# Gate projection beside q, k and v: SiLU from the staging tile, turned outputs emptied by ScalarE

**Profile.** One profiled execution on the slowest core, in us unless ns is written; L12 is line 12 of the kernel. 1 busy time (PEld: TensorE's weight loads), 2 busy tenths in 40 slices (PEclk: granted clock), 3 DMA queues, 4 the chain that ended last, 5 costly groups with the idle time before them and its releaser, 6 DMA issues.

```text
span 4594.1 us, 90192 instructions; the slowest of 8 cores (4554.4 to 4594.1 us)
## 1 busy us (share of the span) xinstructions
PE 3384.0 (74%) x30024; PEld 2003.7 (44%) x30024; DVE 2333.3 (51%) x2757; ACT 2470.6 (54%) x4291; POOL 2046.2 (45%) x2727
## 2 busy tenths in 40 slices
PE   4777777777777777765877777778777777777777
PEld 2444444444444444433444444444444444444433
DVE  3334433335666666654534444433465565656556
ACT  4555555545656666554355555555455555555544
POOL 3333333215555655554334433331365565555544
PEclk8778877898878888867988888879778677777878
DMA  4311111332111101121432222233311120210122
GB/s 118 58 29 31 31 31 31 83 102 47 29 24 24 29 16 28 24 70 58 144 56 44 39 39 40 38 65 112 71 27 26 29 33 15 33 29 18 25 65 94
DMA packets 265392, 218.90 MB, mean 48 GB/s; under 512 B 74912, under 2 KB 239648, under 8 KB 264944
## 3 DMA queue, kind: packets, MB, share of 16 engines
q1 hardware_dynamic: 160688, 154.41, 10.9%
q0 software_dynamic: 104256, 58.73, 10.0%
HBM read 170.77 MB, written 101.06 MB: 59 GB/s over the span
## 4 chain that ended last, share of the span: by engine, by line
PE 43%; DVE 17%; issue 14%; ACT 11%; POOL 11%; DMA 2%; DVEq 1%; ACTq 0%; POOLq 0%; SPq 0%
PE ps L840 7%; DVE sb_Pb L1242 6%; PE ps L975 5%; PE ps L844 5%; PE ps L820 5%; ACT ps L1023 5%; POOL sb_ab L1293 5%; PE ps L833 5%; PE ps L907 4%; PE ps L963 4%; ACT sb_aTs L1031 3%; POOL sb_rq L1347 3%; PE ps L934 2%; DVE sb_Pb L1215 2%; PE ps L986 2%
## 5 line engine op out<-in xcount | busy, mean ns | idle before, releaser
L1242 DVE TENSOR_TENSOR_SCAN sb_Pb<-ps,sb_Pb,sb_cf 128x1024 f32<-128x1024 f32 (+9 forms) x816 | 1390.0, 1718 | 957.3 <-ACT ps L1023 923.9
L1293 POOL TENSOR_TENSOR sb_ab<-sb_Pb 128x1024 bf16<-128x1024 f32 (+9 forms) x816 | 1139.6, 1397 | 766.5 <-DVE sb_Pb L1242 668.3
L1031 ACT ACTIVATE sb_aTs<-ps 128x1024 bf16<-128x1024 bf16 (+8 forms) x816 | 608.2, 745 | 894.6 <-PE ps L975 892.4
L1016 ACT ACTIVATE sb_Pb<-ps,sb_cf 128x512 bf16<-128x512 f32 (+1 forms) x1024 | 638.2, 663 | 216.8 <-PE ps L907 214.7
L1023 ACT ACTIVATE ps<-ps 128x1024 f32<-128x1024 f32 (+9 forms) x816 | 624.6, 766 | 87.6 <-PE ps L967 44.4
L975 PE MATMUL ps<-sb_c,sb_ab 128*128 128x128 bf16 (+1 forms) x4624 | 455.7, 242 | 166.1 <-POOL sb_ab L1293 122.7
L840 PE MATMUL ps<-sb_wi,sb_hT 128*128 128x384 bf16 (+1 forms) x2112 | 516.0, 379 | 39.5 <-DVE sb_gT L1198 27.0
L844 PE MATMUL ps<-sb_hT,sb_wi 128*128 128x512 bf16 (+1 forms) x1728 | 466.1, 400 | 99.4 <-ACT sb_qT L1073 57.2
L907 PE MATMUL ps<-sb_V,sb_Pb 128*128 128x129 bf16 x4368 | 443.4, 244 | 71.9 <-DVE sb_Pb L1215 71.6
L963 PE MATMUL ps<-sb_kT,sb_qT 64*128 64x512 bf16 (+4 forms) x1296 | 438.6, 406 | 41.5 <-DVE sb_Pb L1242 38.0
L833 PE MATMUL ps<-sb_wi,sb_hT 128*128 128x256 bf16 (+1 forms) x2112 | 348.3, 321 | 154.2 <-DVE sb_gT L1198 123.2
(11 more groups left out here) (86 smaller groups left out, 3589.9 us busy)
## 6 DMA issues: line engine op xcount, KB each, us to landing
sb_xt<-xp SPq DMA_DIRECT2D x64, 512.0 KB, 4.3
sb_wi<-win POOLq DMA_DIRECT2D x32, 1024.0 KB, 10.0
v0p<-sb_stg SPq DMA_DIRECT2D x64, 256.0 KB, 2.3
k0p<-sb_stg SPq DMA_DIRECT2D x64, 256.0 KB, 2.3
x1p<-sb_xt SPq DMA_DIRECT2D x32, 512.0 KB, 4.8
v1p<-sb_stg SPq DMA_DIRECT2D x64, 256.0 KB, 2.4
k1p<-sb_stg SPq DMA_DIRECT2D x64, 256.0 KB, 2.8
sb_xt<-x1p SPq DMA_DIRECT2D x32, 512.0 KB, 3.4
```

Source lines behind the costliest of these rows:

```text
L1016: e.activation(out=dst, in_=src, func=AF.Exp, bias=cf[:pk, st["bcol"]:st["bcol"] + 1]).then_inc(a_exp, 1)
L1031: e.activation(out=aTs[n % 2][:pk, 0:nt, 0:nq], in_=src[:pk, 0:nt, 0:nq], func=AF.Copy).then_inc(a_at, 1)
L1242: e.tensor_tensor_scan(out=P[:, 0:w][:, ::-1], data0=z[:, ::-1], data1=cf[:nq, F_Z:F_Z + 1].to_broadcast([nq, w]), initial=P[:, w:w + 1], ...
L1293: e.tensor_tensor(out=ab[n % 3][:nq, 0:w], in0=Pb[:nq, n % 3, 1:w + 1], in1=Pb[:nq, n % 3, 0:w], op=ALU.subtract).then_inc(g_d, 1)
```

**Starting point.**

| | before |
|---|---|
| time, median of 2 runs | 4585.53 us (4576.39 to 4594.66) |
| the profiled execution, its time | 4595.64 us |
| its span (slowest core) | 4594.1 us |
| spans of the eight cores | 4554.4 to 4594.1 us |
| TensorE matmul busy | 3384.0 us (74%), 30024 instructions |
| ScalarE busy | 2470.6 us (54%) |
| VectorE busy | 2333.3 us (51%) |
| GpSimd busy | 2046.2 us (45%) |
| granted TensorE clock, this core | 0.811 of full speed |
| chain of waits | TensorE 43%, VectorE 17%, issue 14%, ScalarE 11%, GpSimd 11% |

**Reference program.**

```python
def diff_layer(x, ...):            
    h = rms_norm(x, norm_g)
    q, k, v, gate = jnp.split(h @ w_in, [D_A, 2 * D_A, 3 * D_A], axis=-1)
    q = rms_norm(q.reshape(b, s, H_A, 2, DH_A), q_norm)
    k = rms_norm(k.reshape(b, s, H_A, 2, DH_A), k_norm)
    ...                                      # two softmaxes, ALiBi, chunk-causal mask
    o = rms_norm(o, subln_g) * (1.0 - lam_init)
    y = (o.reshape(b, s, D_A).astype(x.dtype) * jax.nn.silu(gate)) @ w_out
    return x + y, k.reshape(b, s, H_A, 2 * DH_A), v

def stick_breaking_layer(x, ...):  
    h = rms_norm(x, norm_g)
    q, k, v, gate = jnp.split(h @ w_in, [D_B, 2 * D_B, 3 * D_B], axis=-1)
    ...                                      # sigmoid, reverse cumulative product, @ v
    y = (o.reshape(b, s, D_B).astype(x.dtype) * jax.nn.silu(gate)) @ w_out
    return x + y, k, v
```

**Modification.** The gate is projected in one matmul with q, k and v (512 columns a tile) in layer 0 and with k and v (384 columns) in layer 1; the separate gate filler is gone. The copies to `stg` are wider. ScalarE forms the tanh from `stg`, GpSimd multiplies and adds to give `gt`, tokens on the partitions. In layer 0 the gate is multiplied in where VectorE normalises the output (two instructions where one was); in layer 1 VectorE takes over the output's copy from ScalarE and multiplies the gate in. ScalarE empties the turned outputs. Layer 1's k and v filler comes in two halves like the others. `th` and `lamv` lie in `sqs`, so the tanh also waits for the last reduction of `sqs`, and the squares for the last `gm`.

```diff
@@ planner
-FILLS = ("qkv", "kv", "q1", "gate", "qkT", "k1T", "ckT", "op", "hT", "oT")
-ACT_EMPTIES = ("qkvev", "kvev", "q1ev", "k1Tev", "qkTev", "ckev", "hev")
-DVE_EMPTIES = ("gst", "og", "opadd")
+FILLS = ("qkvg", "kvg", "q1", "qkT", "k1T", "ckT", "op", "hT", "oT")
+ACT_EMPTIES = ("qkvgev", "kvgev", "q1ev", "k1Tev", "qkTev", "ckev", "hev", "oTev")
+DVE_EMPTIES = ("opadd",)
@@ in_proj
-            for part in range(2):
-                st = [(0, "gate", dict(v=v, bk=bk, F=fg, part=part, u=tag, need=hev, hev=hev))]
-                ...
-                    st += [(1.0, "gth", th), (2.0, "gst", gs)]
-                piece.append(dict(cost=860 * bk["nt"] // 512, stages=st))
@@ tile_pieces
+                            st += [(5.0, "gth", gth), (6.4, "gm", bk["gm"])]
...
+                            st += [(1.8, "gth", gth), (3.2, "gm", bk["gm"])]
...
-                pieces.append(dict(cost=650 if v["layer"] == 0 else 870, stages=st))
+                pieces.append(dict(cost=865 if v["layer"] == 0 else 650, stages=st))
@@ epilogue0, attn1
-                (5.2, "og", blk["og"])]
+                (5.2, "oTev", blk["og"])]
...
-   b.append(("oe", dict(u2=u, blk=blk, tail=[(1.5, "oT", blk["turned"]), (2.8, "og", blk["og"])])))
+   b.append(("oe", dict(u2=hc["u2"], blk=blk, tail=[(1.5, "oT", blk["turned"]), (2.3, "oTev", blk["og"])])))
@@ build_program
-        stg = [sb("stg%d" % i, [128, 4, 384], F32) for i in range(2)]
+        stg = [sb("stg%d" % i, [128, 4, 512], F32) for i in range(2)]
-        gT = [sb("gT%d" % i, [128, NT], BF16) for i in range(2)]
+        gt = [sb("gt%d" % i, [128, 17, 128], BF16) for i in range(2)]
-        th = sb("th", [128, 512], F32)
+        sflat = sqs[:].rearrange("p a b -> p (a b)")
+        th = sflat[:, 0:512].rearrange("p (i d) -> p i d", i=4)
@@ pe_project
-            if name == "kv":
...
             for kc_ in range(4 * it["part"], 4 * it["part"] + 4):
-                if name == "qkv":
-                    ins = e.matmul(bank[:p_, 0:384], hT[:, kc_, c0:c0 + p_], wb[:, kc_, 0:384], ...)
-                else:
-                    f0 = 0 if name == "q1" else 384
-                    ins = e.matmul(bank[:, 0:nt], wb[:, kc_, f0:f0 + 128], hT[:, kc_, t0:t0 + nt], ...)
+                if name == "q1":
+                    ins = e.matmul(bank[:, 0:nt], wb[:, kc_, 0:128], hT[:, kc_, t0:t0 + nt], ...)
+                else:
+                    c0, f0 = t0 + it["i"] * 128, (0 if name == "qkvg" else 128)
+                    ins = e.matmul(bank[:p_, 0:512 - f0], hT[:, kc_, c0:c0 + p_], wb[:, kc_, f0:512], ...)
@@ prog_act
-                elif name == "oe":
-                    ...
-                    e.activation(out=o16[qn % 2][:nq, :], in_=ps[:nq, 5, 0:128], func=AF.Copy)
@@ gth
-                    e.activation(out=th[:, :nt], in_=bank_of(it)[:, :nt], func=AF.Tanh, scale=0.5)
+                    q.wait_ge(a_m, bk["ev"]["am"] + 1)
+                    q.wait_ge(g_gm, it["n"])
+                    q.wait_ge(v_red, bk["reds"])
+                    e.activation(out=th[:p_, :nt_, :], in_=stg[bk["s"]][:p_, :nt_, f0:f0 + 128], func=AF.Tanh, scale=0.5)
@@ act_empty
-                w, p_ = (384 if name == "qkvev" else 256), bk["p"]
+                w, p_ = (512 if name == "qkvgev" else 384), bk["p"]
+                    q.wait_ge(g_gm, old["gm"]["n"] + 1)
...
+            elif name == "oTev":
+                dst, src = oT[:, u["g"], q0:q0 + nqt], bank.bitcast(BF16)[:, 0:nqt]
+                e.activation(out=dst, in_=src, func=AF.Copy, scale=sc[:, HG0:HG0 + 1])
@@ prog_dve
-                elif name == "og":
-                    e.scalar_tensor_tensor(out=oT[:, u["g"], q0:q0 + nqt], in0=bank_of(it).bitcast(BF16)[:, 0:nqt],
-                                           scalar=scal, in1=gT[u["st"]][:, q0:q0 + nqt], op0=ALU.mult, op1=ALU.mult)
+                elif name == "oe":
+                    q.wait_ge(p_av1, qt["lasthc"]["n"] + 1)
+                    q.wait_ge(g_gm, u["gm"]["n"] + 1)
+                    ...
+                    e.scalar_tensor_tensor(out=o16[qn % 2][:nq, :], in0=ps[:nq, 5, 0:128], scalar=0.5,
+                                           in1=gt[u["st"]][:nq, qt["tile"], :], op0=ALU.mult, op1=ALU.mult)
@@ dve_in_proj
-                e.scalar_tensor_tensor(out=gT[v["st"]][:, t0:t0 + nt], in0=th[:, :nt], scalar=1.0,
-                                       in1=bank_of(it)[:, :nt], op0=ALU.add, op1=ALU.mult)
@@ dve_attn0
-                e.tensor_tensor(out=on16[i2][:nq, :nm, :], in0=od[i2][:nq, :nm, :],
-                                in1=om[i2][:nq, :nm, :].to_broadcast([nq, nm, 128]), op=ALU.mult)
+                q.wait_ge(g_gm, u["gm"]["n"] + 1)
+                for m in range(nm):
+                    ins = e.scalar_tensor_tensor(out=on16[i2][:nq, m, :], in0=od[i2][:nq, m, :],
+                                                 scalar=om[i2][:nq, m, :], in1=gt[u["st"]][:nq, blk["q0"] // 128 + m, :],
+                                                 op0=ALU.mult, op1=ALU.mult)
@@ pool_in_proj
+            elif name == "gm":
+                g32 = stg[s_][:p_, :nt_, f0:f0 + 128]
+                q.wait_ge(a_th, it["n"] + 1)
+                e.tensor_tensor(out=th[:p_, :nt_, :], in0=th[:p_, :nt_, :], in1=g32, op=ALU.mult)
+                q.wait_ge(g_g1, it["n"] + 1)
+                e.tensor_tensor(out=gt[v["st"]][:p_, kt:kt + nt_, :], in0=th[:p_, :nt_, :], in1=g32, op=ALU.add)
             elif name == "sq":
                 q.wait_ge(v_red, it["n"])
+                q.wait_ge(g_gm, bk["gm"]["n"])
```

More of the change, by code:

```diff
@@ L112, in emit @@
             self.cnt["mu"] += 1
-        if name in FILLS and it.get("part", 1) == (0 if name == "kv" else 1):
+        if name in FILLS and it.get("part", 1) == 1:
             it["F"]["pm"] = self.cnt["pm"]
@@ L240, in __init__ @@
         self.sq = None
+        self.nred = 0
         self.kc = []
@@ L268, in in_proj @@
                     st = [(0, "q1", dict(v=v, bk=bk, F=fq, part=part, u=tag, need=hev, hev=hev))]
+                    v["lastmm"] = fq
                     if part == 1:
@@ L296, in tile_pieces @@
         bk["kst"] = dict(v=v, bk=bk, u=tag)
-        need = [old["vcast"], old["vst"], old["kst"]] + ([old["kcast"]] if "kcast" in old else []) if old else []
-        name = "qkv" if v["layer"] == 0 else "kv"
+        need = [old["vcast"], old["vst"], old["kst"], old["gm"]] + ([old["kcast"]] if "kcast" in old else []) if old else []
+        name = "qkvg" if v["layer"] == 0 else "kvg"
+        prior = [self.gth] if self.gth else []
+        gth = dict(v=v, bk=bk, u=tag, need=prior)
+        bk["gth"] = gth
+        bk["gm"] = self.gth = dict(v=v, bk=bk, u=tag)
+        v["gm"] = bk["gm"]
         for i in range(bk["ntile"]):
             f = dict()
-            parts = 2 if v["layer"] == 0 else 1
-            for part in range(parts):
+            if v["layer"] == 0:
+                v["lastmm"] = f
+            for part in range(2):
                 hev = [self.hev[v["si"], v["layer"], bk["t0"] // 128 + i]]
                 st = [(0, name, dict(v=v, bk=bk, i=i, F=f, part=part, u=tag, need=hev, hev=hev))]
-                if part == parts - 1:
+                if part == 1:
                     ev = dict(v=v, bk=bk, i=i, F=f, u=tag, need=need, old=old)
@@ L318, in tile_pieces @@
                         else:
+                            st += [(1.8, "gth", gth), (3.2, "gm", bk["gm"])]
+                            bk["reds"] = self.nred
                             bk["kcast"] = dict(v=v, bk=bk, u=tag)
@@ L765, in build_program @@
             sem("g_ors"), sem("v_on"))
-        p_z, a_sg, g_car, v_scan, g_d, p_at, a_at, p_av1, a_oe = (
+        p_z, a_sg, g_car, v_scan, g_d, p_at, a_at, p_av1, v_oe = (
             sem("p_z"), sem("a_sg"), sem("g_car"), sem("v_scan"), sem("g_d"), sem("p_at"), sem("a_at"),
-            sem("p_av1"), sem("a_oe"))
+            sem("p_av1"), sem("v_oe"))
         def bank_free(q, it):
@@ L791, in prog_pe @@
                     pe_attn1(e, q, name, it)
-                elif name in ("qkv", "kv", "q1", "gate", "op"):
+                elif name in ("qkvg", "kvg", "q1", "op"):
                     pe_project(e, q, name, it)
@@ L806, in pe_unit @@
                     q.wait_ge(a_at, u["start"]["aev"])
-                    q.wait_ge(a_oe, u["start"]["oe"])
+                    q.wait_ge(v_oe, u["start"]["oe"])
         def pe_project(e, q, name, it):
@@ L829, in pe_project @@
                 q.wait_ge(a_m, ev["am"] + 1)
-            if name == "kv":
[L831 to L836, removed]
             for kc_ in range(4 * it["part"], 4 * it["part"] + 4):
-                if name == "qkv":
-                    c0 = t0 + it["i"] * 128
-                    ins = e.matmul(bank[:p_, 0:384], hT[:, kc_, c0:c0 + p_], wb[:, kc_, 0:384],
+                if name == "q1":
+                    ins = e.matmul(bank[:, 0:nt], wb[:, kc_, 0:128], hT[:, kc_, t0:t0 + nt],
                                    start=(kc_ == 0), stop=(kc_ == 7))
```

(48 more changed lines are left out.)

36 lines of the change are left out of this document (12 added, 24 removed).

**Predicted.** No engine was full; TensorE, busiest at 74% of the span, led through its projection time and waits on two shared banks. 4585 - 74 - 90 + 80 gave about 4500 us, between 4390 and 4610.

**After the run.** New time over old: 1.0301, so slower.

| | before | after |
|---|---|---|
| median | 4607.52 us (10 runs) | 4734.42 us (11 runs) |
| ratio after to before | | 1.0301, 95% interval 1.0256 to 1.0345 |
| profiled execution, slowest core's span | 4594.1 us | 4731.9 us |
| TensorE busy | 3384.0 us | 3397.0 us |
| ScalarE busy | 2470.6 us | 2585.0 us |

The account below looks back on a forecast made before the run.

Parts of the forecast that it names:

- The gains of 164 us: Both layers: 74 us less TensorE busy time on projections plus 90 us of regained waits on TensorE's shared banks.
- I charge 80 us for both: GpSimd's two added passes a block (about 245 us in all) and layer 1's output copy on VectorE: 80 us lost.
- The gain of 74 us in TensorE's busy time: Projection matmuls, fewer and wider: layer 0 83 us less, layer 1 9 us more, together 74 us less.
- The gain of 90 us in the waits for the gate's bank: TensorE's 123.2 and 27.0 us waits ahead of the two tile projections: 90 of these 150 us gained.
- The danger named for layer 1: Layer 1's output copy on VectorE waits for the value product, delaying the next scan 0.6 us at 272 outputs, 163 us.
- The worst case of 4750 us: Layer 1 scan delays 163 us, GpSimd's work 80 us, waits not regained: about 4750 us; slower by over 2% had chance 0.09.
- the 4540 us given for a saving in layer 0 alone: Only layer 0 saves and the waits are refilled: some 4540 us.

**Why the prediction was wrong.**

The prediction was 4500 us, between 4390 and 4610; the kernel took 4734.42 us, ratio 1.0301.

**The main cause of the loss is the SiLU's two GpSimd passes over the staging tile.** With only them replaced by one VectorE instruction the changed kernel took 4578.66 us, ratio 0.9973, so they are worth 1.0301 / 0.9973, 3.3% or some 150 us. Put alone into the kernel before, two such passes gave 4763.25 us, ratio 1.039. A GpSimd power that lasts as long but touches 13 elements gave 4663.34 us, ratio 1.0154. So part of the cost is time in GpSimd's queue: 62 us in layer 1, where the differences of each strip wait in that queue (TensorE waited 157.1 us for them instead of 122.7). The other part, some 100 us, all in layer 0, is that VectorE and the passes wait for each other. A VectorE multiply with both inputs in the on-chip memory SBUF that begins during a pass ends 0.55 us after the pass does, whatever was left of it. The two multiplies that normalise q and k took 1416 and 1557 ns beside the passes, against 716 and 684 beside the power.

**Two steps of the prediction's sum failed, both by size and one by mechanism.** It took 74 us off for TensorE's busy time and 90 for the waits on the shared banks, and charged 80 for the passes and the output's copy. The gains of 164 us were some 12 us net, and the charge of 80 was some 150. With the charge alone put right the sum would have been 4571 us, inside the range; with the gains alone put right, 4653 us. So the larger miss, 152 of the 234 us, is in the gains, and the kernel became slower because the cost was larger than what was left of them.

**The step "I charge 80 us for both"**, the passes and the output's copy on VectorE together. The passes were expected at 1.9 us a block from half of the 1890 ns of a 1024-element square, and took 2.64 us: 1.27 us each when no multiply of VectorE held them up, the second 0.10 us more on average. A pass with one operand read twice took 1.06 us. Beyond this size, the prediction looked only for who waits behind GpSimd. That VectorE itself must wait for a running pass was missing. VectorE's busy time hides it, as such waits count as busy: it is 2354.7 us after against 2333.3 before, though the change takes the gate's SiLU and the emptying of the turned outputs from it and gives it only the output's copy and the gate's product.

**The gain of 74 us in TensorE's busy time did not come.** It was to come from wider matmuls at 279 ns; they took 295 ns in layer 0 (51 us less than before instead of 83), the 384-column ones in layer 1 took 19 us more instead of 9, and the untouched q projection 21 us more. In all TensorE was busy 3397.0 us against 3384.0. The price of 279 ns was read in another part of the program, the output projection, which itself rose to 296.7 / 1024 = 290 ns: the same matmul's busy time over count differed between these two kernels, and no run shows why.

**The gain of 90 us in the waits for the gate's bank did not come either.** Those waits vanished, 123.2 and 27.0 us, but the idle time before layer 1's tile projection went from 138.1 to 144.8 us, with ScalarE's copies in place of the gate. ScalarE, busy 114 us more, also made TensorE wait 67.3 us for exponentials where it had waited 6.7. So the change without its two passes gave 0.27%, 12 us, where 164 us had been put down; these 12 us are what is left after the output's copy and after a SiLU instruction on VectorE (103 us busy), and what each of the two took was not measured.

**The danger named for layer 1 came and cost nothing that shows.** The output's copy on VectorE did wait, 322.2 us, for the value product. But the idle time before the scans fell from 957.3 to 719.4 us: VectorE waits earlier, for the same TensorE.

```profile
L1242 DVE TENSOR_TENSOR_SCAN sb_Pb<-ps,sb_Pb,sb_cf 128x1024 f32<-128x1024 f32 (+9 forms) x816 | 1390.0, 1718 | 957.3 <-ACT ps L1023 923.9
```

```profile
L1243 DVE TENSOR_TENSOR_SCAN sb_Pb<-ps,sb_Pb,sb_cf 128x1024 f32<-128x1024 f32 (+9 forms) x816 | 1388.6, 1717 | 719.4 <-ACT ps L1019 634.8
...
L1148 DVE SCALAR_TENSOR_TENSOR sb_o<-ps,sb_gt 128x128 bf16<-128x128 f32 (+1 forms) x264 | 74.6, 283 | 322.2 <-PE ps L982 321.2
```

The first line is of the kernel before, the others of the kernel after. With the SiLU on VectorE and that copy left there, layer 1 was 15 us shorter than before. The worst case of 4750 us was near the measured time by luck: 163 us of it were put on this wait. And the 4540 us given for a saving in layer 0 alone do not come out of the prediction's terms: 4585 - 83 + 80 is 4582.

A wait that looked guilty in the profile after was innocent too. ScalarE stood 103.0 us for VectorE's reduction ahead of the tanh. With this wait gone and the passes left, the kernel took 4738.58 us at the same granted clock, no less than 4734.42; with the wait gone and the passes gone, 4587.74 us, no less than with the passes gone alone.

**What to carry to other kernels.**

An elementwise pass moved to a less busy GpSimd is not priced by its own length: look which VectorE instructions with both inputs in SBUF will start while it runs, and add to each what is then left of the pass. The longer the pass, the more it can cost: an instruction of 0.42 us took 2.04 behind a square of 1.89. To tell queue time from interference, add to the old kernel once the passes themselves and once an instruction of equal length that touches little data. A wait taken from the engine with the most work is gained only if the wait for the next engine behind it is shorter, so sum the idle time before the whole group and not the part that names the culprit.

**What the runs showed of the hardware.**

A VectorE multiply with both inputs in SBUF waits for the end of a GpSimd pass that is running when it begins. In the kernel with two passes added, 864 multiplies of 512 elements began with 0.56 to 1.22 us of a pass left and ended 0.54 to 0.55 us after it; 686 ns is what they take beside the power. The tiles need not be the same: in the kernel before, 168 of these multiplies began during a pass of 256 elements over another tile and took 1.02 to 1.10 us. It goes the other way too: the second passes that began during such a multiply took 1522 ns on average, against 1265 ns where no such multiply was running and no VectorE instruction began in them.

Other VectorE instructions did not wait. The gate's product with one input in PSUM took 0.67 to 0.69 us beside the added passes, as without them. The scan of 1024 elements in layer 1, whose main input is in PSUM, took 2348 ns on average in the 561 cases of the kernel before in which GpSimd was in a difference of 1024 elements when it began, and 2350 ns where no GpSimd pass ran beside it.

The Trainium skill, page "SBUF — State Buffer", section "Who interferes with whom", says that a VectorE instruction with two SBUF inputs contends with a GpSimd instruction that reads SBUF, and the runs agree, by the numbers above. The same section has whoever issues first hold the shared ports for the whole instruction while the other fully blocks. For the passes the runs agree with that, too. The power differs: it reads SBUF and lasted 2.43 us, and three multiplies beside it stayed at 0.68 to 0.69 us. The power differs from the passes in its elements, 13 against 512, and in its operation; which of the two frees VectorE no run here tells apart.
